# Two-layer diffusion backbone: modulation weights in three buffers, one loaded during the input projection

## What was changed

The pieces from 4 on take turns in three buffers. The first of the three lies in a part of the arena that is free from the start, and piece 4 is loaded into it right after the input projection's weights have been issued. The other two lie where `w_out` is loaded. GpSimd issues the loads of pieces 5 to 23 at the end of the first layer's input projection, each when the piece three before it has been computed; then it waits until piece 23 has been computed, and issues `w_out`.

```diff
+NWA = 3
 MODS0 = 4
...
     wa_first = [AV(i * 8192, (KD, 512), BF16) for i in range(MODS0)]
-    wa_rest = AV(64832, (KD, 512), BF16)
+    wa_rest = [AV(o, (KD, 512), BF16) for o in (65536, 159744, 167936)]
...
     def wa_buf(i):
-        return wa_first[i] if i < MODS0 else wa_rest
+        return wa_first[i] if i < MODS0 else wa_rest[(i - MODS0) % NWA]
...
-    ld_wa = signal("ld_wa", 16)
+    ld_wa = [signal("ld_wa%d" % i, 16) for i in range(NWA)]
...
             else:
-                w.wait_ge(ld_wa.sem, ld_wa.after(i - MODS0))
+                b, turn_no = (i - MODS0) % NWA, (i - MODS0) // NWA
+                w.wait_ge(ld_wa[b].sem, ld_wa[b].after(turn_no))
...
         def load_wa(i):
             l, pc = divmod(i, NPIECE)
-            if i > MODS0:
-                u = ps[("mod", i - 1)]
+            if i >= MODS0 + NWA:
+                u = ps[("mod", i - NWA)]
                 w.wait_ge(u.filled, u.full)
-            landed = ld_wa0[i] if i < MODS0 else ld_wa
+            landed = ld_wa0[i] if i < MODS0 else ld_wa[(i - MODS0) % NWA]
...
             if l == 0:
+                load_wa(MODS0)
                 e.dma_start(out=wfbd[:], in_=wf_d).then_inc(*ld_wf.one())
...
             w.wait_ge(p_rope.sem, p_rope.after((l + 1) * NQ * 8 - 1))
+            if l == 0:
+                for i in range(MODS0 + 1, 2 * NPIECE):
+                    load_wa(i)
+                u = ps[("mod", 2 * NPIECE - 1)]
+                w.wait_ge(u.filled, u.full)
             for k in range(KD):
                 e.dma_start(out=w_out[:, k, :], in_=w_out_d[l, k * 128:(k + 1) * 128, :]).then_inc(*ld_wout.one())
-            if l == 0:
-                for i in range(MODS0, 2 * NPIECE):
-                    load_wa(i)
```

## What the kernel has to compute

```python
mod_lat = (jax.nn.silu(c) @ w_ada[l] + b_ada[l])[:, None, :]
mod_ctx = (jax.nn.silu(c_ctx) @ w_ada[l] + b_ada[l])[None, None, :]
sh1, sc1, g1, sh2, sc2, g2 = jnp.split(mod_lat, 6, axis=-1)
...
h_lat = rms_norm(x, norm1_g[l]) * (1.0 + sc1) + sh1
...
y_lat, y_ctx = hybrid_mixer(h_lat, h_ctx, ...)   # h @ w_in; differential attention | Fourier | convolution; concat @ w_out
x = x + g1 * y_lat
h_lat = rms_norm(x, norm2_g[l]) * (1.0 + sc2) + sh2
x = x + g2 * swiglu(h_lat, w_ffn1[l], w_ffn3[l], w_ffn2[l])
```

## Where the time went without the edit

| | |
|---|---|
| time, median of 3 runs | 2394.76 us (2392.17 to 2490.51) |
| profiled execution, its own time | 2394.52 us |
| its span (slowest core; cores 2373.8 to 2392.9) | 2392.9 us |
| TensorE matmul busy | 2147.7 us, 90% |
| VectorE busy | 1305.9 us, 55% |
| ScalarE busy | 1090.6 us, 46% |
| GpSimd busy | 179.8 us, 8% |
| chain that ended last | PE 77%, ACT 7%, DMA 7%, issue 4%, DVE 4%, POOL 1% |
| of it DMA arena<-w_ada | 3% |
| of it DMA arena<-rcp and rcp<-arena | 2% and 1% |

### Its profile

The page is one execution under the profiler, slowest core; times in us unless marked ns, Lnnn a source line. Parts: engine busy times, 40 slices in busy tenths (PEclk is TensorE's granted clock), DMA queues, the critical chain, the costliest instruction groups (busy, mean ns, idle before and its releaser), DMA issues.

```text
span 2392.9 us, 38628 instructions; the slowest of 8 cores (2373.8 to 2392.9 us)
## 1 busy us (share of the span) xinstructions
PE 2147.7 (90%) x13964; PEld 926.9 (39%) x13964; DVE 1305.9 (55%) x1768; ACT 1090.6 (46%) x1396; POOL 179.8 (8%) x193
## 2 busy tenths in 40 slices
PE   1997688889899999999994999999989999999994
PEld 0444233322344545545451443222234344444441
DVE  1453587878555434444453555777774544444456
ACT  2453588888755111111112657999975611111113
POOL 2222000000200000000001230000010000000000
PEclk9999899999999999999996999999999999999997
DMA  9612756541452131230119202000037033303203
GB/s 172 126 53 30 112 80 90 90 90 45 147 158 37 18 53 24 30 54 4 24 80 223 60 37 45 28 28 28 28 101 195 8 46 54 50 5 53 27 1 141
DMA packets 90328, 160.00 MB, mean 67 GB/s; under 512 B 4248, under 2 KB 73376, under 8 KB 85792
## 3 DMA queue, kind: packets, MB, share of 16 engines
q0 software_dynamic: 77456, 73.93, 22.6%
q1 hardware_dynamic: 12688, 83.60, 10.3%
HBM read 213.48 MB, written 17.97 MB: 97 GB/s over the span
## 4 chain that ended last, share of the span: by engine, by line
PE 77%; ACT 7%; DMA 7%; issue 4%; DVE 4%; POOL 1%; ACTq 0%; DVEq 0%; SPq 0%; another core or an unknown queue 0%; POOLq 0%
PE ps L852 26%; PE ps L868 14%; PE ps L644 9%; PE ps L630 6%; PE ps L581 5%; PE ps L829 4%; DMA arena<-w_ada 3%; PE ps L658 3%; PE ps L612 2%; ACT arena L1015 2%; DMA arena<-rcp 2%; PE ps L593 2%; PE ps L541 1%; PE ps L604 1%; DMA rcp<-arena 1%
## 5 line engine op out<-in xcount | busy, mean ns | idle before, releaser
L852 PE MATMUL ps<-arena 128*128 128x512 bf16 (+1 forms) x3168 | 659.1, 368 | 10.2 <-ACT arena L1124 10.2
L1015 ACT ACTIVATE arena<-ps 128x1024 bf16<-128x1024 f32 x580 | 560.9, 1023 | 105.7 <-PE ps L630 102.9
L1124 ACT ACTIVATE arena<-ps 128x512 f32<-128x512 f32 (+1 forms) x198 | 113.0, 573 | 806.4 <-PE ps L852 806.3
L852 PEld LDWEIGHTS ps<-arena 128*128 128x128 bf16 x3168 | 310.5, 98 | 349.8 <-issue 16.7
L1408 DVE TENSOR_TENSOR arena<-ps,arena 128x512 bf16<-128x512 f32 (+1 forms) x198 | 130.6, 662 | 491.8 <-PE ps L852 479.7
L644 PE MATMUL ps<-arena 128*128 128x512 bf16 x1160 | 350.1, 389 | 3.2 <-DVE arena L1318 2.6
L868 PE MATMUL ps<-arena 128*128 128x512 bf16 (+1 forms) x1584 | 339.7, 370 | 12.1 <-DVE arena L1424 10.8
L1424 DVE SCALAR_TENSOR_TENSOR arena<-ps,s_modT,arena 128x512 f32<-128x512 f32 (+1 forms) x432 | 302.8, 719 | 42.8 <-PE ps L868 13.3
L1312 DVE SCALAR_TENSOR_TENSOR arena<-arena,s_vT 128x1024 f32<-128x1024 bf16 (+1 forms) x300 | 317.3, 1117 | 0.0
L630 PE MATMUL ps<-arena 64*128 64x256 bf16 x2320 | 229.8, 277 | 38.5 <-ACT arena L1015 35.4
L868 PEld LDWEIGHTS ps<-arena 128*128 128x128 bf16 x1584 | 153.2, 98 | 189.2 <-issue 28.9
(11 more groups left out here) (110 smaller groups left out, 1453.4 us busy)
## 6 DMA issues: line engine op xcount, KB each, us to landing
arena<-w_ffn POOLq DMA_DIRECT2D x30, 1024.0 KB, 18.5
arena<-w_ada POOLq DMA_DIRECT2D x24, 1024.0 KB, 10.6
arena<-rcp SPq DMA_DIRECT2D x34, 512.0 KB, 4.1
arena<-xT SPq DMA_DIRECT2D x8, 2048.0 KB, 13.0
arena<-xs SPq DMA_DIRECT2D x8, 2048.0 KB, 13.0
arena<-w_in POOLq DMA_DIRECT2D x18, 512.0 KB, 48.9
arena<-dft SPq DMA_DIRECT2D x6, 1453.5 KB, 14.1
xs<-arena SPq DMA_DIRECT2D x4, 2048.0 KB, 6.8
```

The source lines that it names most:

```text
L852: ins = e.matmul(u.ap[:, 0:W], lhsT=wb[:, k, jj * 128:(jj + 1) * 128], rhs=h2T[:, k, t0:t0 + W], start=(k == 0), stop=(k == KD - 1))
L1015: e.activation(out=Ebufs[n_s % NE], in_=ps.pair(u.bank), func=AF.Exp, scale=0.125).then_inc(u.emptied, 1)
L1124: e.activation(out=sgs[n_u % 2][:, 0:W], in_=u.ap[:, 0:W], func=AF.Silu).then_inc(u.emptied, 1)
```

## Timing with the edit

Faster: a run takes 0.68% less time than it did.

| | before | after |
|---|---|---|
| time, median of 20 runs | 2394.15 us | 2375.77 us |
| ratio to before | | 0.9932, 95% interval 0.9909 to 0.9956 |
| profiled execution, its own time | 2394.52 us | 2376.83 us |
| its span (slowest core) | 2392.9 us | 2375.3 us |
| mean span of the 8 cores | 2384.7 us | 2365.8 us |

The kernel became faster by 0.68%, which is 16 us of 2394 (10.5 to 21.8 by the interval). The ratio leaves out executions in which the cores of one half of the chip ran slower at a lower clock, so it is not quite the quotient of the medians. 2371 us were forecast; the measured 2375.77 lies in the range of 2363 to 2383.

What follows compares the result with a forecast made beforehand. TensorE was taken to be held at the first attention's start by piece 4's load. Gains of 22.8 + 2.3 + 1.5 = 26.6 us, less 3 us coming back, left 24 us: 2371 us expected, between 2363 and 2383.

Steps and rivals of the forecast that it cites:

- What bounds the kernel there: Start of first layer's attention: TensorE held by piece 4's load behind the output projection's weights, idle 22.83 us; 22.8 us go.
- The sum, 26.6 us: Forecast gain before losses: 22.8 us wait at attention start, 2.3 us two later pieces' waits, 1.5 us slow matmuls.
- No engine works ahead meanwhile: During TensorE's idle stretch at attention start, other engines hang on its steps, so the whole 22.8 us counts as gain.
- 1.5 us for matmuls at the lower pace: After the idle stretch, a piece's 32 small matmuls take 1.04 us instead of 0.63, about eight instruction groups; 1.5 us gained.
- The waits of two later pieces, 2.3 us: Two later pieces waited 1.59 and 0.69 us for their load; up to three buffers save 2.3 us.
- What comes back, 3 us: Loss of 3 us: piece 4's transfer in GpSimd's backed-up projection queue, and three loads outstanding during the first softmax sums' round trip.
- The output projection's weights at no cost: These weights, 9.0 us each to landing, go after the last piece, about 100 us before needed, at no cost.
- The other side, 2400 us by delayed transfers: Added traffic delays second tile's x and every early sums round trip by 5 us or more each, eating 26 us; 2400 us.

## Review

### Why the prediction was right on the outcome and high on the gain

**What bounds the kernel there: right, and the main cause.** The modulation weights `w_ada` are worked off in pieces of 2 MB, and pieces 4 to 23 are computed inside the first layer's attention. The prediction said that TensorE is held at the start of that attention by the load of piece 4, behind the output projection's weights, for 22.8 us. The kernel became faster by 0.68% (0.44 to 0.91%) because this wait went. By the traces of all cores the first layer's attention fell from 386.1 to 366.4 us and every later stage stayed within 1 us; the attention runs in tiles of 18 steps, and the largest idle stretch of TensorE in the first tile fell from 22.4 to 1.7 us as a mean of the cores. Two runs show the parts. With only the early load, one buffer and the old order, the kernel took 0.9958 of before, and piece 5, now first behind the same 6 MB, waited 6 to 10 us. With only the new order and the three buffers it took 0.9965, and piece 4 waited 10.4 us for its own 2 MB. The two stage gains, 9.3 and 9.0 us, add up to nearly the whole.

**The sum, 26.6 us: mis-sized in the first attention tile.** The prediction took the whole 22.8 us as gain, since "No engine works ahead meanwhile". That step failed: ScalarE's table load of 1.28 us and the first exponential ran inside the wait. Without it TensorE waits 1.66 us for them, on every core; in the run with the new order but no early load, where piece 4 still waits 10.4 us, this second wait is not there. The prediction also counted 1.5 us for matmuls at the lower pace behind the idle stretch. That stretch at the lower clock level, 1.2 GHz, is there before, but the kernel after the change has one too, with no long idle stretch ahead of it: two matmuls of 512 columns took 1.04 us at first and later 0.60, and outside its waits the tile takes 19.6 us in both kernels. So nothing of the 1.5 us was won. The price itself was not far off: with the early load but the old order the tile has such a stretch at its start and a second one behind the wait for piece 5, and outside its waits it takes 21.5 us, 1.9 more. The tile gave 20.6 us, where 24.3 were forecast: 22.4 (mean of the cores, the slowest one had 22.8) less 1.7 and small change.

**The waits of two later pieces, 2.3 us: gone, and smaller on most cores.** As a mean of the cores they were 1.1 us (0.3 to 3.0), and after the change no piece waits.

**What comes back, 3 us: the right place, half of the size, and set off elsewhere.** After each attention tile the softmax sums go to memory and come back. The prediction put 3 us on the three loads in flight during the first of these round trips, and on GpSimd's queue in the input projection. The projection lost nothing (163.5 us both). The first two round trips grew from 17.4 to 20.9 us together, and the third and the fifth attention tile, which come after them, by 3.3 and 2.4 us. With one buffer and all else as in the change, the third tile fell from 37.3 to 33.4 us. Over the five kernels that load every piece it took 33.7 us with one buffer and 37.2 with three, a difference of 3.5 with a standard error of 0.9, so there the loads in flight are the cause. The fifth tile stayed at 25.2 us with one buffer, for 24.1 before, so its part is not explained by the buffers alone. Later tiles gained 4.9 us, which was not foreseen; for two of them the cause is open. Against the forecast of 2.3 won and 3 lost, the rest of the attention came out at 0.9 lost. That is nearly the forecast net, but out of other and larger terms, so in this the sum was lucky.

**The output projection's weights at no cost: right.** They start after the last piece and the output projection begins 54.3 us after the last scores, for 54.5 before.

**The slowest core.** 24 us of forecast stand against 19.7 us in the mean of the cores' attention, 17.6 us between the two profiled spans, and 16 us by the ratio. The first two numbers come from single executions. Within the change's own execution the attention takes 355.4 to 373.9 us by core and correlates with the core's span at 0.94, while without the later modulation loads it takes 343.9 to 347.1 us. So the spread of the cores comes with the loads, and the slowest cores are those with the longest attention. Whether the maximum over the cores hides a part of the mean gain is not shown: over the executions behind the ratios (of before, those taken beside the experiments) the mean span of the cores fell by 17.3 us (2384.1 to 2366.8), hardly more than the 16 us of the slowest core.

**The other side, 2400 us by delayed transfers: not seen.** From issue to landing x of the second tile took 13.5 us for 13.2 before (means of the cores), and nothing waited for it. Of the round trips the first two grew by 3.5 us together and the next two by 2.0 from issue to landing, and not by 5 us or more each.

The Trainium skill, page "DMA: Bandwidth & Descriptors", section "Issuing engines are not separate DMA queues", says that transfers started from different engines run on the same 16 DMA engines and interleave, whoever issued them. The traces agree: the modulation weights go through GpSimd's queue and the sums through SyncE's, and when the loads of pieces 5 to 23 were left out of the kernel with one buffer, the waits for the sums fell from 35.6 us to 6.8.

### What to carry to other kernels

When a transfer is the wait that ends last, look at what stands ahead of it in its queue and not only at its own size: here 2 MB waited behind 4 MB that nobody needed for 400 us, and either remedy alone, loading the 2 MB earlier or moving the 4 MB behind them, was worth half. From such an idle stretch subtract what it hides, the first exponential and its table load here, before calling it gain, and don't count the slow first matmuls behind it as gain if the new start is slow too. A bulk load that nobody waits for can still be the cost, by the small round trip that shares the DMA engines with it.

### What the runs showed of the hardware that I had not expected

The contention of bulk loads with a small round trip costs about as much as the wait of 22.4 us that the change removed. With the loads of pieces 5 to 23 left out (38 MB, 19 pieces) the stage fell from 371.4 us with one buffer to 345.1, 26 us, though TensorE waited for these weights only 0.5 to 6.9 us by core; a broadcast of 512 KB back from memory, where it stood in the chain of waits early in the stage, took 3.8 to 11.1 us beside them and 3.3 to 5.4 without. The same contention makes the cores unequal: 343.9 to 347.1 us without it, 357.0 to 376.9 with it. And the lower clock level stood behind gaps of only 1.4 and 1.7 us at the start of the attention. Before the change it came at the same place, 2 to 4 us after the first scores, and lasted through the idle stretch of 22 us; which of the gaps, if any, brought it was not tried. A second idle stretch of 6 to 10 us, with the early load alone, brought a second such stretch that cost 1.9 us.
